# Attention value products in three parts, with a third buffer for the transposed weights

## What was changed

The products of a block run in three parts, one in each of three steps, after the scores and ahead of the transposes. The results come two steps later, and `attn_norm`, `attn_out` and `attn_rest` move one step later with them; `attn_scale`, `attn_norm` and `attn_rest` now stand ahead of `split_lo` on VectorE. The transposed weights go round three buffers (and smaller ones for the narrow blocks), one of them at `H0`, so the branch weights are loaded once the third block's product is done.

```diff
-    pT_group = [at(C0, 4, SEQ), at(G0, 4, SEQ)]
-    pT_last = at(E0 + 1024, NH, P)
+    pT_at = [C0, G0, H0, C0, G0, H0, C0, G0, G0 + 8192, G0 + 11776, C0, C0 + 2048, G0, G0 + 2048, E0 + 1024, E0 + 1536]
...
+    def pT_heads(b, g):
+        return at(pT_at[2 * (NT - 1 - b) + g], 4, P * (b + 1))
+
     def pT(b, h):
-        return pT_group[h // 4][:, h % 4, 0:P * (b + 1)].rearrange("p (c t) -> p c t", t=P) if b else pT_last[:, h:h + 1, :]
+        return pT_heads(b, h // 4)[:, h % 4, :].rearrange("p (c t) -> p c t", t=P)
...
# SyncE, ahead of the branch weights
-        sp.wait_ge(bias_full, 4)
+        sp.wait_ge(pv_full, 3)
...
# ScalarE, unload
-            if i >= NH:
-                act.wait_ge(pv_full, i // NH)
+            if i >= NH + 4:
+                act.wait_ge(pv_full, (i - 4) // NH)
...
-            if j >= 7 and j % 4 == 3:
-                attn_out(j // 4 - 1)
+            if j >= 8 and j % 4 == 0:
+                attn_out(j // 4 - 2)
...
# TensorE
-        def weigh(x):
+        def weigh(x, part):
 
             b = ORDER[x]
-            pe.wait_ge(pt_free, NH * (x + 1))
-            if b >= 4:
-                pe.wait_ge(pt_free2, NH * (x + 1))
-            if x:
-                pe.wait_ge(rows_copied, x)
-            for c in range(b + 1):
+            n = b + 1
+            if part == 0:
+                pe.wait_ge(pt_free, NH * (x + 1))
+                if b >= 4:
+                    pe.wait_ge(pt_free2, NH * (x + 1))
+                if x:
+                    pe.wait_ge(rows_copied, x)
+            for c in range((n * part + 2) // 3, (n * part + n + 2) // 3):
                 for g in range(2):
-                    p = pT_group[g][:, :, c * P:(c + 1) * P] if b else pT_last[:, 4 * g:4 * g + 4, :]
-                    last = pe.matmul(bank[x % 2][HD * g:HD * (g + 1), :], v_tok[:, c, HD * g:HD * (g + 1)], p, start=(c == 0), stop=(c == b))
-            last.then_inc(pv_full, 1)
+                    last = pe.matmul(bank[x % 2][HD * g:HD * (g + 1), :], v_tok[:, c, HD * g:HD * (g + 1)],
+                                     pT_heads(b, g)[:, :, c * P:(c + 1) * P], start=(c == 0), stop=(c == b))
+                if c == b:
+                    last.then_inc(pv_full, 1)
...
-            if j >= 5 and j % 4 == 1:
-                weigh(j // 4 - 1)
+            if j >= 5 and j % 4:
+                weigh(j // 4 - 1, j % 4 - 1)
...
# VectorE, unload_rest
-            if i >= NH:
-                dve.wait_ge(pv_full, i // NH)
+            if i >= NH + 4:
+                dve.wait_ge(pv_full, (i - 4) // NH)
...
+            if j >= 4 and j % 4 == 0:
+                attn_scale(j // 4 - 1)
+            if j >= 8 and j % 4 == 0:
+                attn_norm(j // 4 - 2)
+            if j >= 9 and j % 4 == 1:
+                attn_rest(j // 4 - 2)
             if j in (PAIRS - 4, PAIRS - 3):
                 split_lo(dve, j - PAIRS + 4)
-            if j >= 4 and j % 4 == 0:
-                attn_scale(j // 4 - 1)
-            if j >= 7 and j % 4 == 3:
-                attn_norm(j // 4 - 1)
-            if j >= 8 and j % 4 == 0:
-                attn_rest(j // 4 - 2)
+        attn_rest(NT - 2)
```

## What the kernel has to compute

```python
def block(args):                       # one of 8 blocks of 128 queries
    ...
    _, idx = lax.top_k(score, k_sel)   # 256 chosen keys
    ksel = jax.vmap(lambda kb, ib: kb[ib])(k, idx)
    vsel = jax.vmap(lambda vb, ib: vb[ib])(v, idx)
    ...
    s = jnp.einsum('bqgrd,bqkgd->bqgrk', qg, ksel).astype(jnp.float32) * attn_scale + bias
    s = jnp.where(valid[:, :, None, None, :], s, -jnp.inf)
    p = jax.nn.softmax(s, axis=-1).astype(vsel.dtype)
    o = jnp.einsum('bqgrk,bqkgd->bqgrd', p, vsel)
    return o.reshape(B, Q_BLOCK, ATTN_WIDTH)
```

## Where the time went without the edit

| | us |
|---|---|
| median of 3 runs | 1758.02 |
| range of the runs | 1756.29 to 1760.23 |
| the profiled execution's own time | 1757.27 |
| its span in the trace | 1755.5 |
| TensorE matmuls busy in the span | 1598.0 (91%) |
| VectorE busy | 1028.2 (59%) |
| ScalarE busy | 713.9 (41%) |
| first scores to last scores of the attention | 659.1 to 806.6 |

### One profiled run, no edit

One profiled execution on the slowest core, in us unless ns is written; L12 is line 12 of the kernel. 1 busy time (PEld: TensorE's weight loads), 2 busy tenths in 40 slices (PEclk: granted clock), 3 DMA queues, 4 the chain that ended last, 5 costly groups with the idle time before them and its releaser, 6 DMA issues.

```text
span 1755.5 us, 21135 instructions
## 1 busy us (share of the span) xinstructions
PE 1598.0 (91%) x7451; PEld 1256.2 (72%) x7451; DVE 1028.2 (59%) x1682; ACT 713.9 (41%) x1137; POOL 512.2 (29%) x381
## 2 busy tenths in 40 slices
PE   4897999999999997888989957999999998999996
PEld 2683477888888883445877745888888887887875
DVE  4677999844747476664444479555555554334343
ACT  5325513264665556564012344333433332222232
POOL 1310022243444522231001165455445443002002
PEclk8999999999999999998999988999999999999998
DMA  9562211221212242001443311223222223643441
GB/s 329 175 242 60 73 49 49 85 87 34 73 49 71 69 136 63 1 1 60 144 163 125 132 48 48 77 93 96 72 72 90 77 96 131 241 147 130 147 164 58
DMA packets 133931, 177.89 MB, mean 101 GB/s; under 512 B 9566, under 2 KB 91609, under 8 KB 133852
## 3 DMA queue, kind: packets, MB, share of 16 engines
q1 hardware_dynamic: 125210, 157.98, 27.8%
q10 hardware_dynamic: 8066, 16.78, 2.5%
q0 software_dynamic: 576, 2.10, 0.3%
HBM read 143.79 MB, written 32.52 MB: 100 GB/s over the span
## 4 chain that ended last, share of the span: by engine, by line
PE 66%; issue 16%; DVE 9%; ACT 5%; POOL 2%; DMA 1%; SPq 0%; POOLq 0%; DVEq 0%; ACTq 0%
PE pp L526 18%; PE pp L528 18%; PE pp L527 18%; PE pp L1664 3%; PE pp L1480 2%; DVE arena L2031 2%; PE pp L1802 2%; PE pp L1773 2%; PE pp L1486 1%; DVE arena L2230 1%; DVE cb_lo L2384 1%; POOL x L932 1%; DVE h_part L2359 1%; ACT arena L1293 1%; PE pp L1503 1%
## 5 line engine op out<-in xcount | busy, mean ns | idle before, releaser
L526 PE MATMUL pp<-cb_hi,wp_hi 128*128 128x512 f32 x616 | 243.4, 395 | 17.3 <-DVE cb_lo L2384 8.8
L528 PE MATMUL pp<-cb_hi,wp_lo 128*128 128x512 f32 x616 | 242.6, 394 | 0.0
L527 PE MATMUL pp<-cb_lo,wp_hi 128*128 128x512 f32 x616 | 242.4, 393 | 0.0
L943 POOL TENSOR_TENSOR wp_sum<-raw 128x512 f32<-128x512 f32 x110 | 147.8, 1351 | 203.9 <-PE pp L528 203.2
L2368 DVE TENSOR_TENSOR wp_lo<-wp_sum,wp_hi 128x512 fp32r<-128x512 f32 x110 | 97.1, 885 | 152.0 <-ACT wp_hi L1380 151.8
L839 POOL TENSOR_TENSOR e_lo<-arena,e_hi 128x1024 fp32r<-128x1024 f32 (+1 forms) x38 | 95.2, 2506 | 295.1 <-ACT e_hi L1026 295.1
L526 PE MATMUL pp<-hT_hi,e_hi 128*128 128x512 f32 x416 | 168.1, 404 | 7.6 <-POOL hT_lo L831 6.1
L2053 DVE TENSOR_SCALAR_CACHE_REDUCE arena<-arena,bound 128x384 bf16<-128x384 f32 (+2 forms) x192 | 169.4, 942 | 0.8
L527 PE MATMUL pp<-hT_lo,e_hi 128*128 128x512 f32 x416 | 164.2, 395 | 0.0
L528 PE MATMUL pp<-hT_hi,e_lo 128*128 128x512 f32 x416 | 164.2, 395 | 0.0
L526 PE MATMUL pp<-w_hi,hid_hi 128*128 128x512 f32 x352 | 140.4, 399 | 13.4 <-DVE hid_lo L2313 9.7
(11 more groups left out here) (257 smaller groups left out, 3262.1 us busy)
## 6 DMA issues: line engine op xcount, KB each, us to landing
arena<-in_w_ada SPq DMA_DIRECT2D x48, 512.0 KB, 8.2
raw<-in_w_ffn_down SPq DMA_DIRECT2D x44, 512.0 KB, 3.5
arena<-in_w_in SPq DMA_DIRECT2D x33, 512.0 KB, 3.9
raw<-in_w_ffn_gate SPq DMA_DIRECT2D x22, 512.0 KB, 5.0
raw<-in_w_ffn_up SPq DMA_DIRECT2D x22, 512.0 KB, 5.1
hidden_t<-stage SPq DMA_DIRECT2D x22, 512.0 KB, 3.0
hid_in<-hidden_t SPq DMA_DIRECT2D x44, 256.0 KB, 3.7
gates_t<-arena ACTq DMA_DIRECT2D x32, 256.0 KB, 2.1
```

Source lines behind the costliest of these rows:

```text
L526: nc.tensor.matmul(out, ah, bh, start=start and k == 0, stop=False)
L527: nc.tensor.matmul(out, ah, bl, start=False, stop=False)
L528: last = nc.tensor.matmul(out, al, bh, start=False, stop=stop and k == len(pairs) - 1)
L943: pool.tensor_tensor(wp_sum[n % 4], ff_weight(m, a), ff_weight(m, b), op).then_inc(sum_ready, 1)
```

## Timing with the edit

Slower: a run takes 0.69% more time than it did.

The changed kernel takes 1771.22 us (median of five runs, 1766.58 to 1771.59), against 1757.47 us for the kernel before measured beside it (five runs): a ratio of 1.0069, interval 1.0053 to 1.0086. It is slower by 13.7 us. The span of the profiled execution is 1769.5 us, 14.0 us longer than before's 1755.5.

What follows compares the result with a forecast made beforehand. In the attention stage TensorE is busy most of the time, so only its waits for the softmax can be won: 1.0 + 1.3 + 0.7 = 3.0 us, from 1758.0 to 1755.0 us, between 1751.2 and 1758.8.

Steps and rivals of the forecast that it cites:

- the treatment of the moved normalisation: End of attention: scaling and normalising come ahead of the low part of the first branch weights, within a 0.7 us gain.
- strongest way to a slower time: Parts hide nothing and about 2 us lengthen the tail, giving 1760.0 us; slower by over 0.2% had chance 0.08.
- Wide blocks: Blocks six, five and four: a part hides about 0.3 us of TensorE's wait in one step each, 1.0 us.
- Narrow blocks: Steps newly given a last part: about 1 us of product hides transposes' waits of 0.53, 0.43 and 0.32 us, 1.3 us.
- The end: Second-last block's product, 3.31 us, falls into halves, the second landing where TensorE waits anyway; 0.7 us gain.
- The tail: Normalisation, high copy and rest of the second-last block, about 2 us, stand ahead of the last recurrent transposes: 1760.0 us.
- Later branch weights: Branch weights load about 100 us later, still some 25 us ahead of their use, at no cost.

## Looking back

### Why the prediction was wrong

**The step that failed** was the treatment of the moved normalisation. The forecast of 1755.0 us priced it in one place only, at the end of the attention, and there as part of a gain; its strongest way to a slower time was a tail of 2 us. It did not ask who else waits for the normalisation. The exponentials do: from the third block on, the first exponential of a block waits until the normalisation of the block two before is done. That wait cost nothing before, because the normalisation ended at 713.4 us and the exponential started at 715.2. Moved behind the score reads, unloads and scaling of the very step in which the exponential needs it, the normalisation ended at 718.55 us in the changed kernel and made ScalarE stand 3.4 us there, and 15.0 us over six blocks. The unload behind that exponential came late, and with it the next product.

**The main cause, with its numbers.** The cause is that the normalisation, moved one step later, comes after the exponential that waits for it. With the normalisation, the high copy and the rest moved into the places of the change, but the product in one piece, the old buffers and the early loads, the kernel went from 1757.9 to 1771.8 us; the whole change measures 1771.2. With the whole change kept and only the exponential's wait moved to the scaling, which reads the row sums that are overwritten, the time was 1752.7 us. With the normalisation and the high copy put back and the wait left alone it was 1753.2 us.

**How the loss divides.** The stage is 12.7 us longer than before. TensorE's waits in front of a product rose by 10.4 us, from 1.8 to 12.2; its other idle time fell by 4.1. The remaining 6.4 us are a longer busy time, and go with the clock: the changed kernel and the one with the wait replaced issue the same work, but TensorE is busy 136.9 us in the stage in the one and 130.5 in the other, at a mean granted clock of 0.92 against 0.97. Behind the longest wait, 2.49 us, eight matmuls of a part took 3.68 us where they otherwise took 1.94; the granted clock was 0.50 in that stretch (784.7 to 788.3 us), which is the lower of its two levels, 1.2 GHz, against 1.00 (2.4 GHz) for the same part in the kernel with the wait replaced. The Trainium skill, "TensorE: Matmul & The Clock Gate", in Part 1 on the clock gate, says that the clock has only a full and a half level, and is at the half one after the engine has been idle; the granted 1.00 and 0.50 agree with the two levels.

**The gain: its sum came out, but in part by luck.** 3.0 us had been forecast. With the wait replaced the stage is 3.3 us shorter than before, and 3.2 us with the normalisation put back. The two runs divide as follows, up to the product of block four (761.55 us in the kernel before), up to the second scores of the last block (799.86), and to the first branch product.

- *Wide blocks, 1.0 us expected, because a part hides a wait for VectorE in one step of each block:* 0.2 us with the wait replaced. The waits for VectorE's minimum shrank as forecast, by 0.9 us in sum (10.1 to 9.2 in the stage). But three pieces cost more than one: 28 matmuls lasted 6.16 us from the start of the product to the next transposes, and 2.73 + 1.87 + 1.87 = 6.47 us in parts. That 0.3 us for each product was left out, and takes back nearly all of it. (The wait of 0.51 us that the forecast went by is one step's; the steps around it waited 0.25 or 0.26 us already.) With the normalisation put back it was 0.5 us, of which 0.3 lie ahead of the first part, where TensorE ran at a granted clock of 1.00 in place of 0.72; this has nothing to do with the parts.
- *Narrow blocks, 1.3 us expected, because a last part hides the transposes' wait for an exponential:* 1.4 us with the normalisation put back. The waits were hidden, and more than the waits alone was saved: in the first of these steps transposes that had taken 1.77 us up to the next scores took 1.03. Here too the pieces cost 0.3 us for each product. With the wait replaced it was 2.5 us, since the waits of 0.59 us before two products went as well. In that kernel the high copy stands behind a block's last unloads on ScalarE and no longer ahead of them, which would explain it.
- *The end, 0.7 us expected, because half of the second-last block's product falls into a wait:* 1.2 us with the normalisation put back and 0.6 with the wait replaced, but not for that reason. The forecast took 3.31 us as the cost of this product. Its eight matmuls ran at a granted clock of 0.55 (800.9 to 804.1 us), close to the lower level, while the two parts of 1.08 us ran at 1.00 in both kernels: about 1.2 us that came from the clock. The wait of 2.19 us behind the product is as long in all three, so the second half was not hidden in it. With the wait replaced two new waits, 0.55 and 0.22 us, stand before the last block's transposes. What the new order of the normalisation and the low part of the weights gave by itself was not shown.
- *The tail, priced at 2 us in the slower forecast:* it did not lengthen. From the end of the wait of 2.19 us to the first branch product it lasted 12.3 us before and with the wait replaced.
- *Later branch weights, no cost expected:* held. With the wait replaced they had landed by 766 us and were first read at 797.7 us.

**What stays open.** With the wait replaced the medians differ by 5.2 us, but the stage by only 3.3. In the profiled executions 1.5 us of the remainder lie ahead of the attention, in code that does the same in both; the five traces, one of each kernel, entered the stage between 656.2 and 659.6 us. Whether that is chance was not tested. Why the clock fell in some places and not in others stays open too.

### What to carry to other kernels

Before an instruction is moved later, list every wait on the semaphore it signals, on all engines, and compare the time of each waiter with the new time of the signal; a wait that costs nothing today has a slack, and this one's was 1.8 us. A wait that guards a buffer should name the last reader of that buffer, not a later instruction that happens to follow it: here that change of one line turned a loss of 13.7 us into a gain of about 5, of which 3.3 us lie in the attention stage. The Trainium skill, "Perfetto Trace Analysis", under Optimization Strategy, advises finding the gaps on the limiting engine and then the semaphore and the instruction that updates it; here the 12.2 us in front of the products led that way in two steps, over the unload and the exponential to the normalisation.

### What the runs showed of the hardware that was not expected

After some waits of about 2 us TensorE's clock was down, and after others of the same length it was not. A wait of 1.99 us stands before the product of the block with 640 keys both in the changed kernel and in the kernel before with only the normalisation and what follows it moved. In the changed kernel the eight matmuls behind it took 1.94 us at a granted clock of 1.00; in the other the twenty matmuls took 6.15 us in place of 4.51, at a mean of 0.72. Behind the wait of 2.20 us before the product of the block with 384 keys it was the other way round: a mean of 0.50 in the changed kernel and 1.00 in the other. Nor is a long wait needed: in the kernel before, the product at 800.94 us ran at 0.55 behind a wait of 0.59 us. So the length of the one wait does not decide it here, and what does was not tested. An idle stretch added to a stage cost its own length and, at times, more time in the matmuls behind it, 1.74 us for the eight matmuls behind the wait of 2.49 us.
